# One kernel of two transformer blocks: the stretch from retention to the second block put in a written order per engine, with two norms' row factors multiplied in when a product leaves PSUM

**Profiler page.** How to read it: one execution, slowest core, us unless ns; L and a number is a source line. 1 busy time by engine, 2 the same in 40 slices (tenths; PEclk the granted TensorE clock), 3 DMA queues, 4 the chain that set the end, 5 groups by cost and what they waited for, 6 DMA issues and landing times.

```text
span 2573.3 us, 29372 instructions
## 1 busy us (share of the span) xinstructions
PE 2411.1 (94%) x11836; PEld 1913.7 (74%) x11836; DVE 1267.9 (49%) x1976; ACT 963.0 (37%) x1686; POOL 271.8 (11%) x289
## 2 busy tenths in 40 slices
PE   6999788887999999799999999999999999899999
PEld 3766666655877877588898988877666688688887
DVE  3353344335553644466576777633454543542442
ACT  3234234334222222344444444435444432331331
POOL 0000000003000011023122223311111000000000
PEclk9999899988999998799999999999999999899999
DMA  4211122202544532011100000111000234233332
GB/s 159 74 59 49 41 98 90 66 33 91 189 153 159 186 122 96 17 50 42 42 29 18 26 18 25 49 54 58 18 22 26 88 124 131 72 94 97 98 99 82
DMA packets 60038, 195.70 MB, mean 76 GB/s; under 512 B 6656, under 2 KB 11520, under 8 KB 59520
## 3 DMA queue, kind: packets, MB, share of 16 engines
q1 hardware_dynamic: 59904, 193.83, 22.6%
HBM read 187.25 MB, written 6.55 MB: 75 GB/s over the span
## 4 chain that ended last, share of the span: by engine, by line
PE 83%; DVE 9%; ACT 4%; POOL 2%; issue 2%; DMA 0%; SPq 0%; DVEq 0%; ACTq 0%; POOLq 0%
PE ps L130 79%; PE ps L133 4%; DVE r L155 3%; DVE sb L163 2%; DVE sb L155 2%; ACT sb L142 2%; ACT r L142 1%; DVE sb L160 1%; POOL sb L155 1%; POOL sb L146 1%; ACT sb L143 0%; ACT L140 0%; POOL sb L160 0%; DMA sb<-in_w_aq 0%; DVE sb L172 0%
## 5 line engine op out<-in xcount | busy, mean ns | idle before, releaser
L130 PE MATMUL ps<-r 128*128 128x512 f32 (+1 forms) x7032 | 1616.9, 388 | 69.1 <-DVE r L155 59.4
L130 PEld LDWEIGHTS ps<-r 128*128 128x128 f32 x7032 | 1285.1, 191 | 366.5 <-DVE r L155 66.0
L130 PE MATMUL ps<-sb 128*128 128x128 f32 (+5 forms) x3806 | 749.4, 344 | 69.2 <-ACT sb L142 44.9
L130 PEld LDWEIGHTS ps<-sb 128*128 128x128 f32 (+1 forms) x3806 | 536.4, 198 | 239.7 <-issue 119.3
L155 DVE TENSOR_TENSOR r<-sb,r 128x1024 fp32r<-128x1024 f32 (+3 forms) x437 | 451.1, 1039 | 524.9 <-ACT r L142 524.1
L142 ACT ACTIVATE r<-sb 128x1024 fp32r<-128x1024 f32 (+3 forms) x437 | 375.4, 878 | 534.9 <-PE ps L130 302.1
L142 ACT ACTIVATE sb<-ps 128x512 f32<-128x512 f32 (+3 forms) x556 | 250.8, 470 | 660.1 <-PE ps L130 484.7
L155 POOL TENSOR_TENSOR sb<-sb 128x512 f32<-128x512 f32 (+3 forms) x173 | 194.0, 1126 | 1751.2 <-ACT sb L142 1111.8
L155 DVE TENSOR_TENSOR sb<-ps,sb 128x256 f32<-128x256 f32 (+1 forms) x252 | 147.8, 596 | 243.4 <-PE ps L130 236.3
L163 DVE SCALAR_TENSOR_TENSOR sb<-sb 128x512 f32<-128x512 f32 (+5 forms) x240 | 231.1, 974 | 73.2 <-ACT sb L142 70.9
L142 ACT ACTIVATE sb<-sb 128x512 f32<-128x512 f32 (+5 forms) x286 | 143.4, 518 | 105.4 <-DVE sb L181 29.2
(11 more groups left out here) (23 smaller groups left out, 171.0 us busy)
## 6 DMA issues: line engine op xcount, KB each, us to landing
sb<-in_w_mlp SPq DMA_DIRECT2D x64, 512.0 KB, 3.5
sb<-in_w_mod SPq DMA_DIRECT2D x48, 512.0 KB, 4.4
sb<-in_w_qkv SPq DMA_DIRECT2D x24, 512.0 KB, 3.2
sb<-in_w_g SPq DMA_DIRECT2D x22, 512.0 KB, 3.3
sb<-in_w_u SPq DMA_DIRECT2D x22, 512.0 KB, 3.3
sb<-in_w_out SPq DMA_DIRECT2D x16, 512.0 KB, 3.5
sb<-in_w_down SPq DMA_DIRECT2D x16, 512.0 KB, 3.6
sb<-in_w_gate SPq DMA_DIRECT2D x16, 512.0 KB, 3.3
```

The source lines that it names most:

```text
L130: return QUIET if self.e is None else self.e.matmul(o, l, r, start=start, stop=stop)
```

**Old kernel.**

| | us |
|---|---|
| median of three runs | 2575.87 |
| the profiled execution | 2575.18 |
| its span, first to last instruction | 2573.3 |
| TensorE busy in it | 2411.1 (94%) |
| VectorE busy | 1267.9 (49%) |
| ScalarE busy | 963.0 (37%) |
| POOL busy | 271.8 (11%) |
| mean granted TensorE clock | 0.967 |

**Reference program.**

```python
# first block
y = hybrid_mixer(rms_norm(x, pre_mix_g), ...)      # attention beside retention, then y @ w_out
x = x + rms_norm(y, post_mix_g)
q = rms_norm(x, pre_mem_g) @ w_q                   # 4 heads of 256
k, v = split(rms_norm(mem, mem_norm_g) @ w_kv)     # mem: 256 tokens
o = softmax(q k^T / 16) v
x = x + rms_norm(o @ w_o, post_mem_g)
g, u = split(rms_norm(x, pre_ffn_g) @ w_gate_up)   # hidden width 2816
x = x + rms_norm((silu(g) * u) @ w_down, post_ffn_g)
# second block begins
mod = silu(c) @ w_mod + b_mod                      # for x, and for 256 context tokens
h  = rms(x, norm_attn) * (1 + scale) + shift
hc = rms(ctx, norm_attn) * (1 + scale_c) + shift_c
... (h and hc) @ w_in ...
```

**Change tried.** Diff, cut to its core:

```diff
-        for name in ("w_out", "w_km", "w_qm", "w_om"):
-            columns(name, range(8))
+        columns("w_out", range(8))
+        columns("w_km", range(2))
+        rows("w_qk", 0)
+        columns("w_km", range(2, 4))
+        for mt in range(4, 8):
+            columns("w_qm", [mt])
+            columns("w_km", [mt])
+        rows("w_ok", 0)
+        columns("w_om", range(4, 8))
+        rows("w_gu", 0)
...
-            columns("w_down", range(8), 11, k0)
+            columns("w_down", range(8), 11, k0, few=k0 > 0)
...
+        def mem_pool(e):
+            e.wait_ge(*at("mem_in"))
+            for k in range(KT):
...
+                e.tt(o, x, x, MU).then_inc(*up("mem_pq", k))
...
+        def gained_act(e, tag, prev, gain, row, before=()):
...
+                e.wait_ge(*at(*xnew(prev, k)))
+                e.act(R(HT + k * NT, NT), S(XT + k * NT, NT), ACT.Copy, scale=sm(gain, k)).then_inc(*up(tag + "_hi", k))
+                yield
+                square_act(e, tag, k, S(XT + k * NT, NT))
+                yield
+            root_act(e, tag, row, sums=(tag + "_zsum", 1))
...
+        def gained_dve(e, tag, gain, lo):
...
+                e.stt(R(lo + k * NT, NT), S(XT + k * NT, NT), sm(gain, k), R(HT + k * NT, NT).bitcast(F32), MU,
+                      SU).then_inc(*up(tag + "_lo", k))
...
+        def project_four(e, cs, hi, lo, ev, bs):
+            for i, c in enumerate(cs):
...
+                for k in (2 * i, 2 * i + 1):
+                    e.wait_ge(*at(ev, k))
+                    for j, b in enumerate(bs):
...
+                        m = three(e, P(b * 512, NT), R(w["hi"] + o, 128), R(w["raw"] + o, 128), R(hi + k * NT, NT),
+                                  R(lo + k * NT, NT), k == 0, k == KT - 1)
...
+        def mem_query_dve(e):
+            e.wait_ge(*at("pm_rs"))
...
+                e.stt(S(qT + mt * NT, NT), P(BK["xq", mt] * 512, NT), 0.0625, S(R0, NT), MU, MU).then_inc(*up("x_q", mt))
...
+        def hidden_dve(e):
+            e.wait_ge(*at("pf_rs"))
...
+                e.tt(S(hidL + i * NT, NT), P(BK["f_r", mt] * 512, NT), S(R2, NT), MU).then_inc(*up("f_r", mt))
...
+        def hidden_pool(e):
...
+                e.wait_ge(*at("fs", mt))
+                e.tt(h, h, S(R2, NT), MU).then_inc(*up("f_p", mt))
...
+        def last_dve(e):
...
+                    e.stt(S(HT + k * NT, NT), S(XT + k * NT, NT), S(A1 + 2 * k, 1), S(R3, NT), MU, MU).then_inc(*up("hx_a", k))
...
+                    e.stt(R(o, NT), S(o, NT), S(MOD + 2 * (k - 1), 1), R(XT + (k - 1) * NT, NT).bitcast(F32), AD,
+                          SU).then_inc(*up("hx_lo", k - 1))
...
+        TURNS0 = {
+            "PE": ("rrrrrrrrrrrrrrrrrmmssssssssissssisssssiiiVVVVtVVVVtVVVVttVVVVVtoooooooooooooooooKKeKKqqqqqqqeqKKxxxx"
+                   "qvvqvvKvvKCCxxxxKqvvqvvKvvKqqKxxxxKqvvqvvqKvvKKKxxxxxOvvOvvOvvvOOOOOOOOOOOOOOeffffffeeffffffffffffff"
...
+                   "fffMfffMfffMfffMfffMffffMDMDDDDDDDDD"),
+            "DVE": ("wwwwsssswssssmmmssssmmmmmmsssssmmmmmmmmnnnwnwnnwnnwnttwtwttyyyywyywyyywwwwwwwwwzzwhhzzzhhzzwhzhwzhhh"
+                    "wqqwqqxwxxxvvvvvqvccwwxxxxvvvvvqvwwccqwwxxxxvvvvvqqvwwccwxxxvxxvvvvvvwcccwwwwwwwZZggZZZggZZwggZwgggZ"
+                    "wMMMffwMFFfFwFMFwFMfwMFwFMfwMFwFMfwMFwFMfwMwFFfwMFMwFfMwFwFMfwMFMwFfMwMwFFMwwMMwwMwMwMwMwMwwMMwwMMww"
...
+                    "MwwCCCCDDDDDDDDCCCCCCCCDDDDDDDDDDDDDDDDDCCC"),
...
+            "POOL": ("mmmmmmmmmaaaaaaaACCaCAaCaCaCaCCCCCCCCCCCaaaaaaaAaaAaaafffffffffffffffffffffffaaaaaaaAAA"),
+        }
...
         def tensor(e):
...
-            ret_pe(e)
-            out_pe(e)
-            cross_pe(e)
-            ffn_pe(e)
+            mid_pe(e)
```

More of the change, by code:

```diff
@@ L788, in program, with fence @@
         RTF = [T0 + i * 512 for i in range(4)]
[L790 to L791 removed]
+        def fence(e, events):
+            for x in events:
                 e.wait_ge(*at(*x))
[L793 to L835, removed]
[L836 to L844 removed]
@@ L997, in end_dve, with x_dve @@
+        def x_dve(e, tag, Z, row, gain):
             e.wait_ge(*at(tag + "_rs"))
@@ new lines, in program, with mem_query_pe @@
+        XST = [T0 + 7168 + i * 4 for i in range(8)]
+        assert R0 + 512 <= XSC[0] and XST[7] + 4 <= SBW
+        SQ["p2"] = SQ["pf"] = [T0, T0 + 512]
+        def mem_query_pe(e, low, high):
+            bs = [high() for _ in range(4)]
+            yield from project_four(e, CI["w_qk", 0], HT, HM, "pm_lo", bs)
+            for mt, b in enumerate(bs):
+                free[b], BK["xq", mt] = [("x_q", mt)], b
+            yield
+            e.wait_ge(*at("pm_zsum", 1))
+            for mt in range(4, 8):
+                b = low()
+                yield from project(e, CI["w_qm", mt], KT, [(b, NT, *cols_of(HT, HM, NT), lambda k: [("pm_lo", k)])], 4)
+                free[b], BK["xq", mt] = [("x_q", mt)], b
+                yield
@@ L1263, in mods, with mods_pe @@
+        def mods_pe(e, high):
+            b = high()
+            for k in range(8):
                 for m in range(8 * k, 8 * k + 8):
@@ new lines, in ctx_pe, with ctx_act @@
+        def ctx_pe(e, low):
+            b = low()
+            fence(e, [("ctx_pa", KT - 1)] + free[b])
+            e.matmul(P(b * 512, NC), ONES, S(SQ["ctx"][0], NC), True, True).then_inc(*up("ctx_sum", 0))
+            free[b], BK["ctx"] = [("ctx_ln",)], b
+            yield
+        def ctx_act(e):
+            root_act(e, "ctx", RC, NC, last=0)
+            yield
+            e.wait_ge(*at(*aside))
+            for k in range(KT):
+                e.wait_ge(*at("hc_g", k))
+                e.act(R(hcH + k * NC, NC), S(hcT + k * NC, NC), ACT.Copy).then_inc(*up("hc_hi", k))
+                yield
@@ new lines, in program, with last_sums_pe @@
+        O2 = placed(C2, W)
+        W2 = hcT + 2048
+        R3 = W2
+        def last_sums_pe(e, high):
+            yield from row_sum_pe(e, "p3", high)
+            b = high()
+            for k in range(KT):
+                fence(e, [("pa_sq", k)] + (free[b] if k == 0 else []))
+                if k == 0:
+                    free[b], BK["pa"] = [("pa_ln",)], b
+                e.matmul(P(b * 512, NT), ONES, S(SQ["p3"][k % 2], NT), k == 0, k == KT - 1).then_inc(*up("pa_sum", k))
+                yield
@@ L2038, in program @@
         }
-        def walk_streams(table, engine, streams):
-            for x in table[engine]:
-                next(streams[x], None)
-            for g in streams.values():
-                whole(g)
-        def over(heads, part, *args):
-            for h in heads:
-                yield from part(h, *args)
         def gdn_pe(e):
```

933 lines of the change are left out of this document (509 added, 424 removed).

**Forecast.** The prediction took order, not volume, as the cost: TensorE waits for a norm at every stage's start and its clock sinks. Gains 32 + 32 + 17 + 25.7 = 106.7, less 5, gave 2575.2 - 101.7 = 2473 us, range 2450 to 2505.

**After the run.** Faster: a run takes 4.7% less time than it did.

The changed kernel takes 2454.44 us (median of four runs, 2453.50 to 2455.51); beside it on the same chip the kernel before took 2575.47 (2572.96 to 2576.82). The ratio is 0.9531, with a 95% interval from 0.9515 to 0.9548: 121 us less. Forecast were 2473 and a range from 2450 to 2505, so sign and range hold, and the gain came out 19 us larger than forecast.

A forecast was written before the change was run, and what follows sets the result against it.

The forecast's parts named there:

- Stage 1: Retention, memory values and out projection: memory values run beside the norm, VectorE sets the pace; 92 us, gain 32.
- Stage 2: Memory attention, from out to the end of the memory output projection: other products run beside the heads; 166.6 us, gain 32.
- attention's own work: Memory attention's own TensorE time, priced at 36.8 us from 44.34 at clock 0.83.
- upper bound of 182: Memory attention's slow bound in us, described as half of attention's 15 us of idleness staying.
- Stage 3: Feed-forward part: first product at 7.7 us, column sums in the down projection's gaps; 395.5 us, gain 17.
- reserve of 3: Feed-forward part: 3 us set aside, within 0 to 19, in case VectorE's cover for a pair is gone.
- (b): Feed-forward part: POOL and VectorE hold each other, 20 pairs lose 0.95 us each; 2489 us, chance 0.14.
- (e): Feed-forward part: TensorE stands for each pair's whole uncovered chain, 7.5 us, 20 times; 2623 us, chance 0.03.
- Stage 4: Last norm to beta and decay product: modulation's sums gone but for one group, shorter chains; 41 us, gain 25.7.
- The 5 us for the clock: Taken off the gains: two joins leave TensorE idle 3 to 5 us each, some 2.5 us lost to clock after such a gap.
- rival (a): Whole kernel: the forecast itself, all named waits have other TensorE work beside them; 2473 us, own range 2455 to 2490, chance 0.63.
- Rival (d): Whole kernel: the reserves (3 + 5 + 2 + 5 us) are not needed; 2458 us, chance 0.07.

**Why the prediction was right, and where its terms were off.**

Windows of the changed kernel on which this rests: the memory values to the out projection's start; in stage 2 the stretch to the first product, the eight steps with the second norm's sum, and all behind them; in stage 3 the first products with the sum.

```profile
295.49:321.37 25.88, 24.41 (x116) 19.48 (x114) 24.35 (x76) 15.44 (x28) 0.00 (x0) 1.00 0.43 144
365.02:376.08 11.06, 7.63 (x53) 6.49 (x52) 7.26 (x9) 8.23 (x13) 0.00 (x0) 0.97 0.46 174
376.08:407.52 31.44, 28.77 (x100) 21.80 (x101) 26.92 (x20) 11.82 (x18) 29.09 (x23) 0.85 0.24 90
407.52:523.76 116.24, 115.16 (x563) 92.94 (x562) 48.88 (x90) 49.32 (x96) 14.76 (x14) 1.00 0.23 77
531.45:556.61 25.16, 21.99 (x76) 16.69 (x77) 21.92 (x19) 10.77 (x16) 12.93 (x8) 0.84 0.17 52
```

**Stage 1** (92 forecast, 89.80): the memory values cover the norm, as forecast (10.1 us come back without that). The pace was less VectorE's than I had it: its list came to 24.35 us in the first row, not 28.8, beside 24.41 of TensorE, which waited 1.1 for it at the end. So the out projection starts at 46.2 and not at 48. Memory's norm beside the scores, the other part of this gain, was not undone by itself.

**Stage 2** (166.6, 158.74) holds the largest difference. The first product comes 11.06 after the projection's end, 12.2 were forecast; the terms listed for it add up to 10.96, so that sum was wrong and its terms right. The eight steps with the sum take 31.44 where 29 were forecast (22 + 2 + 5). POOL's additions, held at 5 us of waiting for the sum, cause none there; they slow VectorE's low parts instead (2.65 of waiting), and the clock is 0.85. The mis-sized term is "attention's own work (44.34 at clock 0.83: 36.8)". Of the 116.24 us behind the eight steps, less the query and key tiles and the output projection as forecast (86.6) and two waits of 0.5, 28.6 are left for attention, 8.2 less than I took. I had read a busy row of short, dependent instructions as work; between other products the same work shows itself shorter. The 2 us for stalls were 1.0. The upper bound of 182 holds all of attention's 15 us of idleness; the half that it names makes 174.

**Stage 3** (395.5, 395.20): the first product is at 7.69 (7.7 forecast), and the pairs run without a gap. The first steps with the sum take about 30.7 instead of 27, their reserve of 3 included: the low parts take that reserve (waits of 2.92 and 0.25), and the clock is 0.84. Tiles that were shorter than forecast make up for it: the forty take about 218 and not 220, and the second half of the down projection 72.9 and not 74.8, as a tile with a group takes 9.33 and not 9.57. So the close total is in part luck. Rivals (b) and (e) did not occur, and doubling POOL's product shows how far (b) was.

**Stage 4** (41, 36.13): each step was a little shorter than its reserve: the first x at 6.4 (7.7), the x tiles 11.6 (12), the norm 3.3 (4), the modulated x 11.1 (12), the rest 3.7 (5.3). That the half-clock sums were the cost here is shown by the run that puts them back.

**The 5 us for the clock** were too little: the clock took 0.15 of 31.44 us and 0.16 of 25.16 at the two joins, 4.7 and 4.0 by this estimate, and the stage terms had put the same steps at full clock. In the measured stages that loss is contained. The forecast's stages and this term give 700.1, the measured stages 679.9; the 20 between them, attention's 8.2 the largest part, are what the time came out lower by. The time lies just below rival (a)'s own range, 2455 to 2490. Rival (d), reserves not needed, gave 2458 and is nearest, but by its number only: the reserve in stage 3 was used up and the one for the clock overrun. That errors of both signs ended inside the range is in part luck; what held is the mechanism of the stages, other work of TensorE beside each norm.

**What to carry to other kernels.**

TensorE, waiting for a norm, loses the wait and then clock as well, so a row factor that can be multiplied in at eviction is worth its extra operations: the early start that it allows brought 32 us here, and doubling its 22 POOL products cost 2. Cost short dependent work by what it takes between other products, not by its busy time where it stood alone. When a helper engine is taken out of the way, price the work on the engine that takes it over first: it may be as long as the wait it removes.

**What was not expected of the hardware.**

The column sums of the modulation took 37.9 us without a gap at 0.50 of the clock, although TensorE's row is full there, and 1.84 a group between tiles of the down projection. The same waits in TensorE (6.1 us) went with a clock of 0.85 in one order and 0.95 in another, and a join that nobody edited took 29.9 to 32.8 us at clocks of 0.89 to 0.79. A float32 product of 128x512 for a sum over the partitions adds 0.9 us to a step, four times a product of the rounded parts (2.75 for 12). And the part of the kernel that nobody touched varied by 4 us between profiles, for reasons that no run here settles.
